# Bias of key tiles as a factor after the exponential, norms summed on VectorE, compression with its weights held in the array

**Trace summary.** The page is one execution under the profiler, slowest core; times in us unless marked ns, Lnnn a source line. Parts: engine busy times, 40 slices in busy tenths (PEclk is TensorE's granted clock), DMA queues, the critical chain, the costliest instruction groups (busy, mean ns, idle before and its releaser), DMA issues.

```text
span 3285.0 us, 59548 instructions; the slowest of 8 cores (3263.4 to 3285.0 us)
## 1 busy us (share of the span) xinstructions
PE 3073.9 (94%) x19578; PEld 1497.8 (46%) x19578; DVE 1291.4 (39%) x2863; ACT 1616.1 (49%) x2867; POOL 232.1 (7%) x440
## 2 busy tenths in 40 slices
PE   5988999999879999999999999999999999999998
PEld 1434444444334444445444454445544455445543
DVE  3335442554224443443434424344243442443242
ACT  1243352445224553366524765257752677678731
POOL 2311222011110100000000100001000000000000
PEclk9989999999989999999999999999999999999999
DMA  8999999547894444434354434534244332422244
GB/s 161 168 156 213 215 166 168 121 149 177 171 211 119 142 131 129 142 97 123 117 160 117 128 88 131 155 95 128 83 134 153 92 97 78 125 65 70 73 141 129
DMA packets 236433, 436.67 MB, mean 133 GB/s; under 512 B 29259, under 2 KB 52043, under 8 KB 234860
## 3 DMA queue, kind: packets, MB, share of 16 engines
q1 hardware_dynamic: 176172, 317.59, 32.7%
q0 software_dynamic: 56256, 112.05, 19.9%
q10 hardware_dynamic: 3712, 3.21, 0.4%
HBM read 455.07 MB, written 62.44 MB: 158 GB/s over the span
## 4 chain that ended last, share of the span: by engine, by line
PE 79%; DMA 7%; ACT 4%; DVE 4%; issue 4%; SPq 1%; POOL 0%; DVEq 0%; ACTq 0%; POOLq 0%
PE psb L747 17%; PE psb L724 16%; PE psb L734 16%; PE psb L881 9%; PE psb L907 5%; PE psb L883 4%; PE psb L761 3%; PE psb L933 3%; PE psb L821 2%; DMA W<-wu 1%; DMA W<-wd 1%; DMA W<-scr_w 1%; PE psb L713 1%; PE psb L777 1%; DMA scr_wd<-W 1%
## 5 line engine op out<-in xcount | busy, mean ns | idle before, releaser
L1101 ACT ACTIVATE PT<-psb 128x512 bf16<-128x512 f32 x1452 | 836.4, 598 | 355.2 <-PE psb L881 186.3
L724 PE MATMUL psb<-hF,W 128*128 128x512 bf16 x2816 | 763.8, 384 | 34.6 <-DVE hF L1165 25.1
L734 PE MATMUL psb<-hF,W 128*128 128x512 bf16 x2816 | 753.8, 381 | 12.1 <-DVE actT L1187 6.8
L747 PE MATMUL psb<-actT,W 128*128 128x512 bf16 x2816 | 714.4, 382 | 1.2 <-DMA W<-wd 1.2
L1171 DVE SCALAR_TENSOR_TENSOR th<-th,psb 128x512 f32<-128x512 f32 x352 | 241.4, 686 | 631.6 <-ACT th L1007 631.2
L1007 ACT ACTIVATE th<-psb 128x512 f32<-128x512 f32 x352 | 210.2, 597 | 537.6 <-PE psb L724 531.5
L881 PE MATMUL psb<-QS,KS 128*128 128x512 bf16 x1056 | 399.6, 380 | 11.5 <-ACT PT L1101 8.6
L724 PEld LDWEIGHTS psb<-hF,W 128*128 128x128 bf16 x2816 | 257.0, 98 | 300.1 <-issue 66.5
L907 PEld LDWEIGHTS psb<-Vs,PT 128*128 128x128 bf16 x4224 | 265.6, 98 | 262.0 <-issue 34.3
L734 PEld LDWEIGHTS psb<-hF,W 128*128 128x128 bf16 x2816 | 255.3, 98 | 263.9 <-issue 27.4
L747 PEld LDWEIGHTS psb<-actT,W 128*128 128x128 bf16 x2816 | 254.3, 98 | 247.3 <-issue 13.3
(11 more groups left out here) (159 smaller groups left out, 2533.6 us busy)
## 6 DMA issues: line engine op xcount, KB each, us to landing
W<-scr_wg SPq DMA_DIRECT2D x264, 256.0 KB, 2.7
W<-scr_wu SPq DMA_DIRECT2D x264, 256.0 KB, 2.8
W<-scr_wd SPq DMA_DIRECT2D x192, 256.0 KB, 2.7
W<-wg POOLq DMA_DIRECT2D x88, 256.0 KB, 9.3
W<-wu POOLq DMA_DIRECT2D x88, 256.0 KB, 9.4
W<-scr_wd SPq DMA_DIRECT2D x96, 192.0 KB, 2.4
W<-scr_wfm SPq DMA_DIRECT2D x72, 256.0 KB, 3.9
W<-wd POOLq DMA_DIRECT2D x64, 256.0 KB, 10.8
```

Source lines behind the costliest of these rows:

```text
L724: mm = pe.matmul(psb[bank_of["gate", n, f]][:, :], lhsT=wt[:, k, :], rhs=hF[:, k, :], start=k == 0, stop=k == 7)
L734: mm = pe.matmul(psb[bank_of["up", n, f]][:, :], lhsT=wt[:, k, :], rhs=hF[:, k, :], start=k == 0, stop=k == 7)
L747: mm = pe.matmul(psb[bank_of["dn", n, d]][:, :], lhsT=wt[:, f - 8 * s, :], rhs=actT[:, f, :], start=f == 0, stop=f == NF - 1)
L1101: act.activation(out=PT[t % 4][:, :], in_=psb[bank_of["sc", t]][:, :], func=AF.Exp, scale=0.125).then_inc(*S["ex"].up(t))
```

**Timings so far.**

| | before |
|---|---|
| time, median of 3 runs | 3282.59 us (3280.92 to 3284.17) |
| profiled execution, own time / span | 3286.5 us / 3285.0 us (cores 3263.4 to 3285.0) |
| granted clock, mean of each core | 0.981 to 0.987 |
| TensorE matmul busy | 3073.9 us (94%), 19578 instructions |
| VectorE busy | 1291.4 us (39%), 2863 |
| ScalarE busy | 1616.1 us (49%), 2867 |
| chain that ended last | PE 79%, DMA 7%, ACT 4%, DVE 4%, issue 4% |
| DMA share in the first 560 us, slices of 80 us | 0.85 to 1.06 |

**Reference program.**

```python
# one layer; x is (8, 4096, 1024) float32, one sequence a core
x = x + 0.5 * swiglu(rms_norm(x, g1), ...)           # D_FF 2816
h = rms_norm(x, g2); proj = h @ w_in
z_a, q, k_c, v_c, k_s, v_s, k_w, v_w, g = split(proj)
y_a = gmlp_mixer(gelu(z_a), ...)
# NSA: 8 heads of 64 in 2 key groups, queries in blocks of 128
kc, vc = compress(k_c), compress(v_c)   # gelu((blocks of 32 positions, step 16, + pe) @ w1 + b1) @ w2 + b2
s_c = q @ kc.T * SCALE + rel_bias[t5_bucket(dist_c)] ; p_c = softmax(masked s_c)
idx = top_k(block importance from p_c, 16)           # selected blocks of 64 keys
s_s = q @ ks[idx].T * SCALE + rel_bias[t5_bucket(dist_s)]
s_w = q @ kw.T * SCALE + rel_bias[t5_bucket(dist_w)] # window of 512 keys
y_b = g0 * softmax(s_c) @ vc + g1 * softmax(s_s) @ vs[idx] + g2 * softmax(s_w) @ vw
x = x + concat(y_a, y_b) @ w_out
x = x + 0.5 * swiglu(rms_norm(x, g3), ...); out = rms_norm(x, g4)
# t5_bucket is constant from distance 128 on, so only near keys differ in bias
```

**Patch.** Three things change. (1) The bias of near key tiles is no longer added by matmuls: the tables hold exp(bias) in float32 (the window's mask is 0 or 1), the exponential of such a tile goes to one of three float32 buffers E32, and VectorE multiplies it with the table into PT, one tile later in the list; `pv` comes three tiles after `sc` rather than two, and PT has six buffers rather than four. Compressed tiles keep their bias matmuls. (2) A norm's eight squared tiles are added on VectorE and one matmul of ones sums over partitions. (3) The compression holds w1 in the array and streams the tokens (stored in the order that makes them contiguous), so the hidden layer comes out feature-major: bias and gelu are one ScalarE step from PSUM, and the add on VectorE, the transposing matmuls and the copy behind them are gone. The norm gains are also loaded first, and the preparation of WsT moves from the setup into the first feed-forward.

```diff
-    return [("sq", ni, k) for k in range(8)] + [("ones", ni), ("ln", ni), ("rt", ni)] + [("hn", ni, k) for k in range(8)]
+def square(ni, k):
+    return [("sq", ni, k)] + ([("add", ni, k - 1)] if k > 1 else [])
+def root(ni):
+    return [("add", ni, 7), ("ones", ni), ("ln", ni), ("rt", ni)]
...
-                G.append((8, [("ones", pre), ("ln", pre), ("rt", pre)]))
+                G.append((1, root(pre)))
...
-            G.append((4, [("cw", b, kv, pc)]))
+            G.append((2, [("cw", b, kv, pc)]))
+        G[-1][1].append(("hg", b, kv))
...
+def near(tile):
+    return {0: "TD", 1: "TS", 4: "TW" if tile.kind == "w" else None}.get(tile.c - tile.keys) if tile.kind != "c" else None
...
+    def multiply(t):
+        while bare and bare[0] <= t:
+            G[-1][1].append(("bm", bare.pop(0)))
...
     def weigh(t):
+        multiply(t)
...
-        if len(lag) == 2:
+        if len(lag) == 3:
             weigh(lag.pop(0))
         G[-1][1].append(("ex", t))
+        multiply(t - 1)
+        if near(TILES[t]) is not None:
+            bare.append(t)
         lag.append(t)
...
     A = ffn_groups(0, mid=4, post=1)
+    A[48][1].append(("wst",))
...
-    PT = [sb("PT%d" % i, [128, 512], BF16) for i in range(4)]
+    PT = [sb("PT%d" % i, [128, 512], BF16) for i in range(6)]
...
+    E32 = rq + [sb("E32", [128, 512], F32)]
...
-            for k in range(8):
-                q.wait_ge(*S["sq"].at(ni, k))
-                mm = pe.matmul(psb[bank_of["ss", ni]][:, :], lhsT=onesm[:, :], rhs=norm_source(ni)[:, k, :], start=k == 0, stop=k == 7)
-            mm.then_inc(*S["ssum"].up(ni))
+            q.wait_ge(*S["add"].at(ni, 7))
+            pe.matmul(psb[bank_of["ss", ni]][:, :], lhsT=onesm[:, :], rhs=norm_source(ni)[:, 0, :], start=True, stop=True).then_inc(*S["ssum"].up(ni))
...
-        return [(ident[:, :], t) for t in key_tables(tile)]
...
             for jj in range(4):
                 j = 4 * pc + jj
-                for g in range(2):
-                    at = base + 2 * j
-                    mm = pe.matmul(psb[bank_of["cw", b, kv, g]][0:n, 0:256], lhsT=csrc[kv][g][:, at:at + 16 * (n - 1) + 1:16],
-                                   rhs=wt[:, jj, :], start=j == 0, stop=j == 15)
+                at = first + j // 8
+                for ch in range(2):
+                    unit = wt[:, jj, 128 * ch:128 * ch + 128]
+                    if b == 0:
+                        hb = pe.matmul(psb[bank_of["hb", kv]][:, ch:ch + 1], lhsT=unit, rhs=pesb[:, kv, j:j + 1],
+                                       start=j == 0 and ch == 0, stop=False, skip_group_check=True)
+                    mm = pe.matmul(psb[bank_of["cw", b, kv, ch]][:, 0:2 * n].rearrange("p (g n) -> p g n", g=2), lhsT=unit,
+                                   rhs=csrc[kv][:, j % 8, :, at:at + n], start=j == 0, stop=j == 15)
...
-            q.wait_ge(*S["ex"].at(t))
+            q.wait_ge(*S["ex" if near(tile) is None else "bm"].at(t))
...
         def ex(t):
             q.wait_ge(*S["sc"].at(t))
-            act.activation(out=PT[t % 4][:, :], in_=psb[bank_of["sc", t]][:, :], func=AF.Exp, scale=0.125).then_inc(*S["ex"].up(t))
+            out = PT[t % 6]
+            if near(TILES[t]) is not None:
+                i = NEAR.index(t)
+                if i >= 3:
+                    q.wait_ge(*S["bm"].at(NEAR[i - 3]))
+                out = E32[i % 3]
+            act.activation(out=out[:, :], in_=psb[bank_of["sc", t]][:, :], func=AF.Exp, scale=0.125).then_inc(*S["ex"].up(t))
...
+            for ch in range(2):
+                op = act.activation(out=hidT[:, kv, :, ch, n0:n0 + n],
+                                    in_=psb[bank_of["cw", b, kv, ch]][:, 0:2 * n].rearrange("p (g n) -> p g n", g=2),
+                                    func=AF.Gelu_apprx_tanh, bias=hbias[:, kv, ch:ch + 1])
...
+        def add(ni, k):
+            src, total = norm_source(ni), rstd[ni % 2][:]
...
+            v.tensor_tensor(out=src[:, 0, :] if k == 7 else total, in0=total if k > 1 else src[:, 0, :], in1=src[:, k, :],
+                            op=ALU.add).then_inc(*S["add"].up(ni, k))
...
+        def bm(t):
...
+            v.tensor_tensor(out=PT[t % 6][:, :].rearrange("p (h q) -> p h q", h=4), in0=E32[NEAR.index(t) % 3][:, :].rearrange("p (h q) -> p h q", h=4),
+                            in1=table, op=ALU.mult).then_inc(*S["bm"].up(t))
```

More of the change, by code:

```diff
@@ L100, in _static_consts @@
     j = np.arange(128)[None, :]
-    c["c_tw4"] = np.where(p > j, 0.0, -8.0 * BIG).astype(np.float32)
+    c["c_tw4"] = (p > j).astype(np.float32)
     s = np.arange(T)
@@ L167 @@
 COMPUTE = (
-    "memset tabmm tabcp tabs0 tabs wst hbmm hbias "
-    "sq ssum ln rt h xf gate up th t act dmm dn "
+    "memset tabmm tabcp tabs0 tabs tabx wst hbmm hbias "
+    "sq add ssum ln rt h xf gate up th t act dmm dn "
     "pj u cs qsq bd qln qex qk pv pr vg vss vsc vwc gat gatf vln vex vn gmm gadd gm "
-    "cw hadd hg htr hcp ctail kc kc32 kcs kbd kln kex kct vm vc "
-    "sc ex pvc pvw pvs lmax lrec imp max1 mrep max2 ns coef yb0 nst qm wrec wcoef wtmp yb1 srec scoef stmp yb2 ytr yc "
+    "cw hg ctail kc kc32 kcs kbd kln kex kct vm vc "
+    "sc ex bm pvc pvw pvs lmax lrec imp max1 mrep max2 ns coef yb0 nst qm wrec wcoef wtmp yb1 srec scoef stmp yb2 ytr yc "
     "om oa"
@@ L225, in sel_tiles, with scaled @@
     return [kt for kt in (c - 1, c) if kt >= 0] + list(range(0, c - 1))
+def square(ni, k):
+    return [("sq", ni, k)] + ([("add", ni, k - 1)] if k > 1 else [])
+def root(ni):
+    return [("add", ni, 7), ("ones", ni), ("ln", ni), ("rt", ni)]
+def scaled(ni):
+    return [("hn", ni, k) for k in range(8)]
 def norm_steps(ni):
-    return [("sq", ni, k) for k in range(8)] + [("ones", ni), ("ln", ni), ("rt", ni)] + [("hn", ni, k) for k in range(8)]
+    return [s for k in range(8) for s in square(ni, k)] + root(ni) + scaled(ni)
 def ffn_groups(n, pre=None, mid=None, post=None):
@@ L267, in ffn_groups @@
         if mid is not None and d == 2:
-            G.append((8, [("ones", mid), ("ln", mid), ("rt", mid)]))
+            G.append((1, root(mid)))
     G[-1][1].append(("dr", n, 7))
     if post is not None:
-        G[-1][1].append(("sq", post, 7))
-        G.append((8, [("ones", post), ("ln", post), ("rt", post)]))
+        G[-1][1].extend(square(post, 7))
+        G.append((1, root(post)))
         for k in range(4):
@@ L314, in proj_groups @@
     cw(1)
[L315 to L322, removed]
+    for ci in range(4):
+        gm(ci)
     G.append((0.5, [("vm", b, 0), ("vc", b, 0)]))
@@ L341, in attention_groups @@
     lag = []
+    bare = []
     units = [(4 * b + i // 2, i % 2) for i in range(8)]
@@ L432, in between @@
         for d in range(8):
-            L += [("om", b, d), ("oa", b, d), ("sq", n3, d)]
+            L += [("om", b, d), ("oa", b, d)] + square(n3, d)
     if b == 7:
-        return L + norm_steps(n3)[8:]
+        return L + root(n3) + scaled(n3)
     for i, j in enumerate(QK_COLS):
@@ L438, in between @@
         if b >= 0 and i == 1:
[L439 removed]
+            L += root(n3)
         if i:
@@ L474 @@
 PLAN = plan()
+NEAR = [t for t, tile in enumerate(TILES) if near(tile) is not None]
 USES = []
@@ L547, in build @@
     Vw = sb("Vw", [128, 2, 8, 65], BF16)
-    csrc = [[sb("csrc%d%d" % (kv, g), [128, 16 + TB], BF16) for g in range(2)] for kv in range(2)]
+    csrc = [sb("csrc%d" % kv, [128, 8, 2, 33], BF16) for kv in range(2)]
     kcT = [sb("kcT%d" % g, [128, 256], BF16) for g in range(2)]
@@ L552, in build @@
     VCF = sb("VCF", [128, 2, 2, 128], BF16)
-    TD = [sb("TD%d" % i, [128, 2, 4, 128], BF16) for i in range(2)]
-    TS1 = [sb("TS1%d" % i, [128, 2, 4, 128], BF16) for i in range(2)]
+    TD = sb("TD", [128, 2, 4, 128], F32)
+    TS1 = sb("TS1", [128, 2, 4, 128], F32)
     TCn = sb("TCn", [128, 2, 4, 128], BF16)
     EW = sb("EW", [128, 256], BF16)
-    TW4 = sb("TW4", [128, 128], BF16)
+    TW4 = sb("TW4", [128, 128], F32)
     gates = sb("gates", [128, 4, 24], F32)
@@ L649, in bias_tables @@
         if tile.kind == "c":
-            near = 128 - 8 * tile.c + 128 * tile.keys
-            return [(EW[:, near:near + 128], TCn[:, g, :, :])] if near >= 0 else []
-        return [(ident[:, :], t) for t in key_tables(tile)]
[L654 to L661, removed]
+            at = 128 - 8 * tile.c + 128 * tile.keys
+            return [(EW[:, at:at + 128], TCn[:, g, :, :])] if at >= 0 else []
         return []
@@ L800, in cw @@
             n0, n = ncmp(b)
-            base = 16 * n0 - (b * TB - 16)
+            first = n0 - (32 * b - 1)
             if pc == 0:
-                claim(("cw", b, kv, 0), "Z", "hadd", b, kv, 0)
-                claim(("cw", b, kv, 1), "Z", "hadd", b, kv, 1)
+                for ch in range(2):
+                    claim(("cw", b, kv, ch), "Z", "hg", b, kv)
                 if b == 0:
@@ L807, in cw @@
                 q.wait_ge(*S["cs"].at(b, 8 + kv))
+                if (b, kv) == (0, 0):
+                    q.wait_ge(*S["cpl"].all())
```

(122 more changed lines are left out.)

48 lines of the change are left out of this document (14 added, 34 removed).

**After the run.** Faster: a run takes 1.1% less time than it did.

| | before | after |
|---|---|---|
| undisturbed runs, on one chip | 3280.92 to 3284.31 us | 3249.88 and 3244.90 us |
| ratio after / before | | 0.9892, 95% interval 0.9875 to 0.9909 |
| profiled execution, own time / span | 3286.5 / 3285.0 us | 3249.88 / 3248.3 us |
| TensorE matmul busy / rest of the span (slowest core: 3 before, 6 after) | 3073.9 / 211.1 us | 2896.9 / 351.4 us |
| VectorE busy | 1291.4 us | 1591.5 us |

The change makes the kernel 1.1% faster, 35 us, where 175 were forecast. (The median of all four runs after, 3276.35 us, holds two runs in which cores of a die, or of both, were granted a lower clock, and is not comparable with the median before; the ratio leaves such runs out.) TensorE has 177 us less to do, and stands idle 140 us longer.

The account below looks back on a forecast made before the run. TensorE was taken as the bound, busy 3073.9 of 3285.0 us. Gains of about 202 us (bias, norms, compression, start), less 12 for weight waits and 15 for VectorE queues, gave net 175 and 3108 us, range 3068 to 3152.

Parts of the forecast that it names:

- VectorE's longer queues in attention: Gate banks, top-k chain and last add of each norm come later on VectorE, giving back perhaps 15 us.
- mostly off the path: VectorE's added multiplies and adds, some 367 us, bring it to about 1650 us, a little over half the new span.
- one more tile of lag: In attention, the third tile of lag and two more PT buffers should hide the multiply itself.
- The bias matmuls: In attention, 560 bias matmuls leave TensorE at 0.216 us each, a gain of 121 us.
- The norms: Each of 32 norms keeps one matmul of eight, 224 fewer on TensorE, a gain of 48 us.
- Compression and start: Shorter compression matmuls without transposes and round trips, and an earlier start of the first feed-forward: gains of 28 and 13 us.
- 28 - 8 + 13 = 33 us: Compression gain 28 us, some 8 us back as waits for its weights, and 13 us from the earlier start.
- Weight loads early on: In the first 560 us, DMA engines are as busy as TensorE, so perhaps 12 us of gain become weight waits.
- The forecast's slow case: Multiply not hidden, all 308 stop TensorE for 0.69 us: 212 us back, about 3295 us; chance of slower 0.02.
- the 27 us of other waits: What comes back besides the multiply: perhaps 12 us of early weight waits and 15 us of longer VectorE queues in attention.

**Why the forecast of 3108 us was wrong.**

The main cause: the bias multiply costs 122 us. The changed kernel takes 0.989 of the time before; with its 308 multiplies left out and all else kept it takes 0.952, 3125 us against 3248 (all times here are ratios to the kernel before, times its 3283 us). The forecast had priced VectorE's longer queues in attention at 15 us and called its new work "mostly off the path", since the engine is about half busy over the span; one more tile of lag was to hide the multiply. That is the step that failed. The near tiles (last of the window, one before the diagonal, diagonal, and again for the selected keys) follow one another at each change of head group, just where VectorE has the importance sums, the top-k chain, the scaling of outputs and, beside them, the feed-forward's two products a column. In the place looked at closely, from 2564 to 2572 us of the slowest core, it is busy 3.3 to 3.5 us of 4 (and 3.2 to 3.4 in the windows of two more stalls close behind), and one of its results comes too late for TensorE, which walks a fixed list.

**It is VectorE's queue, not the new dependence.** The forecast said that one more tile of lag and two more PT buffers would hide the multiply. But a variant in which the multiply stays in its place, reads a constant and writes a spare buffer, so that no engine waits for it, takes 0.988 of before, the same as the change: a wait that is hidden altogether gains nothing. The wait moves from the values' matmuls (76.6 us for the multiply in the changed kernel) to the feed-forward's products, the gate th and its product actT: 71.6 us for actT and 38.9 for th in the variant, where the change has 26.9 and 12.3. The three waits together are 115.8 us in the change, the two 110.5 in the variant. The Trainium skill's page "TensorE: Matmul & The Clock Gate", section "Architectural detail: the array is 16× 32×32, not 1× 128×128", says that the queues of ScalarE and VectorE are strictly first in, first out; the trace agrees, in that a multiply whose exponential was done by 2566.72 us starts only at 2569.88, behind the importance sums and the top-k chain, while TensorE idled 3.33 us.

**The price depends on the place.** The same multiplies, detached, with no wait and evenly spaced over the stage, cost 31 us (0.961 against 0.952), and 118 in the cluster. How much of the 87 us between is the crowding is open: in the cluster VectorE also stood idle 70.9 us before them, mostly for their exponentials, and 2.2 us where they were spread. With operands and result in bf16 one takes 418 ns for 683, and the time falls by some 57 us to 3191 us, measured in one run.

**The clock took a part.** With as many matmuls, TensorE's busy time on core 6 is 2896.9 us with the multiplies and 2857.4 us without, and its idle time 351.4 and 259.9 us: 40 us of the difference of 131 are matmuls that ran longer. That core's mean granted clock is 0.972 with the multiplies and 0.980 without, which, as an estimate (0.028 x 3248 less 0.020 x 3117), accounts for some 29 us. After a stall of 3.33 us the granted clock from 2572 to 2576 us was 0.59, so mostly at 1.2 of 2.4 GHz, and a pair of matmuls took 1.04 for 0.59 us.

**The bias matmuls: size off.** They were priced at 121 us. With bias on TensorE, norms and compression changed, the kernel takes 3208 us; with no bias work on any engine, 3125: 83 us. On core 6 TensorE's busy time fell by 102.5 us (2959.9 to 2857.4), but waits for actT went from 7.8 to 28.5 us and those for th from 3.5 to 13.1. The likely reason, not tested by itself, is that with less work between, TensorE reaches the feed-forward's bank before VectorE has freed it. So the bias part, which was to bring the most, lost about 40 us, measured directly with the bias put back (0.977 against 0.989); -83 + 122 is how the variant without any bias work divides it.

**The norms: size off.** 224 matmuls were put at 48 us. With the bias on TensorE the adds bring 23 us (3231 to 3208), and beside the multiply 5 us, inside the intervals. With the bias on TensorE, on core 6, its busy time fell by 56.7 us (3016.6 to 2959.9), but 33 us went into the waits of the sum's matmul: 25.8 us in all for the last add in hP, where the eight matmuls had waited 1.4 us for the squares, and 28.5 for 19.8 us in hF. In the program the order explains it: seven of the eight matmuls could run before the last square was made, and the single one stands behind all adds.

**Compression and start: right in kind, too small.** Forecast 28 - 8 + 13 = 33 us, measured 52 us with these two alone (0.984). The first feed-forward matmul starts at 29.67 us in the changed kernel, 26.27 with these two alone, and 44.74 before; the compression's matmuls fell by 39.4 us (62.1 to 22.7), not by a little under half, and their waits for weights did not grow (25.7 us before and after).

**Weight loads early on.** The forecast took 12 us for them, and the waits for the down projection's cast weights did grow, from 1.2 to 15.1 us; what that is worth alone was not tried.

**In place of the forecast's sum:** 3283 - 52 - 23 - 83 + 122 = 3247 us. The terms are differences between kernels measured one after another, so that they end at the measured time by construction, and another order would divide it otherwise: the adds are worth 23 us before the multiply comes in, and 5 beside it. That the kernel became faster, as forecast, came from the compression, the start and the norms.

**The forecast's slow case** had every one of the 308 multiplies stop TensorE for its 0.69 us and put the time at about 3295 us. By the forecast's own terms it is 3108 + 212 = 3320 us; 3295 leaves out the 27 us of other waits that the forecast itself counts. Measured, a multiply cost 0.40 us on the mean (122 / 308), so the outcome lies between the two cases.

**What to carry to other kernels.**

Before work goes from the bound engine to one that is "half idle", look at that engine in windows of a few microseconds at the spot where the work will stand, and count what already stands in its queue there; here the mean was 49% and the spot looked at over 80%, and 211 us moved there cost 122. A cheap test is to put the work in detached, with a constant in and a spare buffer out: if the time is the same as with the real dependence, more lag and more buffers behind it can't help while it keeps its place, and what is left is shorter operations, another place or another engine. Such an operation may still stand at the head of the queue and wait for its own input, so write down that idle time too. A change of several parts should be timed part by part: this one gains 1.1%, and without its main part 2.3%.

**What the runs showed of the hardware.**

- A multiply of two 128x512 operands took 683 ns in float32 and 418 ns with all three tensors in bf16. The Trainium skill's page "VectorE: DVE Perf Modes", section "The perf-mode tier table (the rule you actually need)", has tensor_tensor at twice the rate for bf16 in SBUF, for 2048 elements; the trace of 512 agrees with the doubled rate only for a part of the time: 265 of 683 ns went away. The norms' adds with one float32 operand or result took 682 to 692 ns.
- A stall cost TensorE twice: 3.33 us idle, with the granted clock at 1.00 up to it, and then, from 1.3 us after its end, a stretch of 4 us at a granted clock of 0.59 in which a pair of matmuls took 1.04 us for 0.59.
- The compression's weight load of 128 rows by 32 columns, taken with a step of 16 elements, took 140 ns on the mean in the kernel before; the load of 128 by 128 contiguous columns after takes 99 ns. How much the step and how much the number of columns does was not told apart. From the groups by form, before and then after:

```profile
L821 PEld LDWEIGHTS psb<-W,csrc 128*32 128x32 bf16 x448 | 48.7, 140 | 49.9 <-issue 49.1
```

```profile
L822 PEld LDWEIGHTS psb<-csrc,W 128*128 128x128 bf16 x512 | 24.1, 99 | 41.0 <-issue 31.8
```
